# A decoder layer on one core: two query heads side by side in one attention unit for the first two token tiles

## The diff under test

For prompt tiles 1 and 0 a unit now holds two heads of its group side by side in one bank (512 and 256 columns), so these tiles have 8 units each, not 16, and 60 units remain in all. Scores are one matmul of the whole width for each head; one maximum instruction yields both heads' maxima, and one copy moves both heads' transposed tiles; the exponential and the scaling are still one instruction for each head. `FILL` gives the same 128 gate steps in fewer, larger portions. The matmuls of the layer norm's second moment move from units 45 and 47 to 53 and 55, behind the last tile's compressed scores in bank 7, which wait for them no more.

```diff
-LN_MEAN, LN_XC, LN_SQ, LN_VAR, LN_TAKE = (13, 29), (14, 30), (15, 31), (45, 47), (46, 48)
+LN_MEAN, LN_XC, LN_SQ, LN_VAR, LN_TAKE = (13, 29), (14, 30), (15, 31), (53, 55), (54, 56)
-UNITS += [(i, r, g, c) for i in (3, 2, 1, 0) for r in range(G) for c in (1, 2) for g in range(KVH)]
+UNITS += [(i, r, g, c) for i in (3, 2) for r in range(G) for c in (1, 2) for g in range(KVH)]
+UNITS += [(i, r, g, c) for i in (1, 0) for r in range(0, G, 2) for c in (1, 2) for g in range(KVH)]
+def heads_of(n):
+    return 2 if UNITS[n][0] < 2 else 1
+COL = [sum(heads_of(m) for m in range(n)) for n in range(NU + 1)]
-FILL = [(2, 2)] * 6 + [(1, 1)] * 16 + [(2, 1), (2, 1), (2, 0)] * 2 + [(2, 2)] * 10 + [(4, 4), (2, 2), (0, 4)]
+FILL = [(2, 2)] * 6 + [(1, 1)] * 16 + [(2, 2)] * 2 + [(4, 4)] * 6 + [(4, 4), (2, 2), (0, 4)]
...
-                nc.gpsimd.tensor_scalar(w, w, rinv[:, n:n + 1], gate, ALU.mult, ALU.mult).then_inc(scaled, 1)
+                k = width(n) // heads_of(n)
+                for j in range(heads_of(n)):
...
+                    w = probs_at[n % 4][:, j * k:(j + 1) * k]
+                    nc.gpsimd.tensor_scalar(w, w, stats(rinv, n)[:, j:j + 1], gate, ALU.mult, ALU.mult)\
+                        .then_inc(scaled, 1)
...
-                    nc.vector.tensor_reduce(nmax[:, n:n + 1], ps[:, n % 3, 0:width(n)], AX.X, ALU.max, negate=True)\
+                    nc.vector.tensor_reduce(stats(nmax, n), ps[:, n % 3, 0:width(n)]
+                                            .rearrange("p (r w) -> p r w", r=heads_of(n)), AX.X, ALU.max, negate=True)\
...
-                if i == 3:
-                    pe.wait_ge(ln_step, 2)
...
+                if q < 2:
+                    k = w // 2
+                    for j in range(2):
+                        for rows, bk in heads:
+                            nc.tensor.matmul(ps[:, bk, j * k:(j + 1) * k], qT[rows, r + j, q * P:(q + 1) * P],
+                                             kvT[rows, c - 1, 0:k], start=(j == 0), stop=False)
+                    for j in range(2):
+                        for rows, bk in heads:
+                            mm = nc.tensor.matmul(ps[:, bk, (j + 1) * k - P:(j + 1) * k], identb[:, :], causal[:, :],
+                                                  start=False, stop=(j == 1))
+                            if j:
+                                mm.then_inc(s_full, 1)
+                    return
...
+                    for x in range(nr):
+                        for j in range(q + 1):
+                            for rows, pt, v0 in heads:
+                                k0 = (x * (q + 1) + j) * P
+                                mm = nc.tensor.matmul(ps[rows, 6, cols[x]], ktok[:, j, v0:v0 + HD], pt[:, k0:k0 + P],
+                                                      start=False, stop=(c == 2 and j == q and x == nr - 1))
...
-                            pe.wait_ge(pct_ok, 6)
+                            pe.wait_ge(pct_ok, 8)
```

More of the change, by code:

```diff
@@ L169, with stats @@
 TAPS = tap_plan()
+def heads_of(n):
+    return 2 if UNITS[n][0] < 2 else 1
+COL = [sum(heads_of(m) for m in range(n)) for n in range(NU + 1)]
+def stats(t, n):
+    return t[:, COL[n]:COL[n + 1]]
 def place(q):
     return 5 - q if q < 4 else q - 4
-FILL = [(2, 2)] * 6 + [(1, 1)] * 16 + [(2, 1), (2, 1), (2, 0)] * 2 + [(2, 2)] * 10 + [(4, 4), (2, 2), (0, 4)]
+FILL = [(2, 2)] * 6 + [(1, 1)] * 16 + [(2, 2)] * 2 + [(4, 4)] * 6 + [(4, 4), (2, 2), (0, 4)]
 def fill_at(p, place):
@@ L197, in width @@
     q, _, _, c = UNITS[n]
-    return (q + 1) * P if q < 4 else (DB * NCS if c == 0 else PAST + NS)
+    return heads_of(n) * (q + 1) * P if q < 4 else (DB * NCS if c == 0 else PAST + NS)
 def build_layer(nc, x_prompt, x_sample, cache_kv, state_kv_win, state_conv, state_ffn, page_table,
@@ L332, in build_layer @@
         rstd = small("rstd", [P, TT])
-        nmax = small("nmax", [P, NU])
-        esum = small("esum", [P, NU])
-        rinv = small("rinv", [P, NU])
+        nmax = small("nmax", [P, COL[NU]])
+        esum = small("esum", [P, COL[NU]])
+        rinv = small("rinv", [P, COL[NU]])
         gtok = small("gtok", [P, TT, 24])
@@ L786, in _ @@
                 pool.wait_ge(rinv_ok, n + 1)
-                gate = gtok[:, q, c * HEADS + g * G + r:c * HEADS + g * G + r + 1] if q < 4 \
-                    else gsel[:, q - 4, c * KVH + g:c * KVH + g + 1]
-                w = probs_at[n % 4][:, 0:width(n)]
-                nc.gpsimd.tensor_scalar(w, w, rinv[:, n:n + 1], gate, ALU.mult, ALU.mult).then_inc(scaled, 1)
+                k = width(n) // heads_of(n)
+                for j in range(heads_of(n)):
+                    gate = gtok[:, q, c * HEADS + g * G + r + j:c * HEADS + g * G + r + j + 1] if q < 4 \
+                        else gsel[:, q - 4, c * KVH + g:c * KVH + g + 1]
+                    w = probs_at[n % 4][:, j * k:(j + 1) * k]
+                    nc.gpsimd.tensor_scalar(w, w, stats(rinv, n)[:, j:j + 1], gate, ALU.mult, ALU.mult)\
+                        .then_inc(scaled, 1)
                 if n in LN_ADD:
@@ L1064, in _ @@
                         act.wait_ge(pt_full, n - 3)
-                    nc.scalar.activation(probs_at[n % 4][:, 0:width(n)], ps[:, n % 3, 0:width(n)], ACT.Exp,
-                                         bias=nmax[:, n:n + 1], accum_out=esum[:, n:n + 1]).then_inc(exp_ok, 1)
+                    k = width(n) // heads_of(n)
+                    for j in range(heads_of(n)):
+                        nc.scalar.activation(probs_at[n % 4][:, j * k:(j + 1) * k], ps[:, n % 3, j * k:(j + 1) * k],
+                                             ACT.Exp, bias=stats(nmax, n)[:, j:j + 1],
+                                             accum_out=stats(esum, n)[:, j:j + 1]).then_inc(exp_ok, 1)
                 m = n - 4
@@ L1436, in _ @@
                     dve.wait_ge(s_full, n + 1)
-                    nc.vector.tensor_reduce(nmax[:, n:n + 1], ps[:, n % 3, 0:width(n)], AX.X, ALU.max, negate=True)\
+                    nc.vector.tensor_reduce(stats(nmax, n), ps[:, n % 3, 0:width(n)]
+                                            .rearrange("p (r w) -> p r w", r=heads_of(n)), AX.X, ALU.max, negate=True)\
                         .then_inc(nmax_ok, 1)
                 if 1 <= n <= NU:
-                    dve.wait_ge(exp_ok, n)
-                    nc.vector.reciprocal(rinv[:, n - 1:n], esum[:, n - 1:n]).then_inc(rinv_ok, 1)
+                    dve.wait_ge(exp_ok, COL[n])
+                    nc.vector.reciprocal(stats(rinv, n - 1), stats(esum, n - 1)).then_inc(rinv_ok, 1)
                 m = n - 5
@@ L1992, in scores @@
                 if p >= 1:
-                    pe.wait_ge(exp_ok, 2 * p - 1)
+                    pe.wait_ge(exp_ok, COL[2 * p - 1])
                 heads = [(slice(g * HD, (g + 1) * HD), (2 * p + g) % 3) for g in range(KVH)]
+                if q < 2:
[11 more added lines that the diff above has]
+                    return
                 if q < 4:
@@ L2027, in turn @@
             def turn(p):
-                pe.wait_ge(scaled, 2 * p + 2)
+                pe.wait_ge(scaled, COL[2 * p + 2])
                 if p >= 1:
@@ L2052, in values @@
                 if q < 4:
-                    cols = slice(r * P, (r + 1) * P)
+                    nr = heads_of(2 * p)
+                    cols = [slice((r + x) * P, (r + x + 1) * P) for x in range(nr)]
                     if c == 1:
                         pe.wait_ge(pct_ok, 2 * (3 - q) + 2)
[L2056 to L2064, removed]
+                        for x in range(nr):
+                            for g, (rows, _, _) in enumerate(heads):
+                                nc.tensor.matmul(ps[rows, 6, cols[x]], vcp[:, rows],
+                                                 pcT[:, (3 - q) % 2, g * G + r + x, :], start=(x == 0), stop=False)
+                    for x in range(nr):
+                        for j in range(q + 1):
[3 more added lines that the diff above has]
+                                                      start=False, stop=(c == 2 and j == q and x == nr - 1))
+                                if j == q and x == nr - 1:
+                                    mm.then_inc(pv_done, 1)
                     return
@@ L2132, in _ @@
                             .then_inc(ln_var, 1)
-            pe.wait_ge(exp_ok, NU)
+            pe.wait_ge(exp_ok, COL[NU])
             pe.wait_ge(pt_ok, NPAIR)
```

## What the kernel has to compute

```python
def masked_softmax(s, mask):
    s = jnp.where(mask, s.astype(jnp.float32), NEG)
    m = jnp.max(s, -1, keepdims=True)
    e = jnp.where(mask, jnp.exp(s - m), 0.0)
    return e / jnp.maximum(jnp.sum(e, -1, keepdims=True), TINY)
...
    s_s = jnp.einsum('bqgrd,bqgnkd->bqgrnk', q, k_s)...      # selected blocks; here all blocks up to t
    s_w = jnp.einsum('bqgrd,bkgd->bqgrk', q, kw)             # window of 512, so all keys up to t
...
    return (gates[:, :, 0][..., None] * o_c + gates[:, :, 1][..., None] * o_s
            + gates[:, :, 2][..., None] * o_w)

def layernorm(x, g, b):
    mu = jnp.mean(x32, -1, keepdims=True)
    xc = x32 - mu
    var = jnp.mean(xc * xc, -1, keepdims=True)
    return (xc * lax.rsqrt(var + EPS) * g + b)
```

## Where the time went without the edit

| | before |
|---|---|
| median of 3 runs | 934.75 us (934.42 to 936.63) |
| profiled execution, time / span | 935.46 us / 933.7 us |
| TensorE busy | 911.6 us, 98% of the span |
| VectorE, ScalarE, GpSimd busy | 570.7, 406.2, 227.0 us |
| chain that ended last, TensorE's part | 84% |
| exponentials of the attention | 76, the first at 225.7 us, the last at 375.4 us |

### Its profile

The page is one execution under the profiler, slowest core; times in us unless marked ns, Lnnn a source line. Parts: engine busy times, 40 slices in busy tenths (PEclk is TensorE's granted clock), DMA queues, the critical chain, the costliest instruction groups (busy, mean ns, idle before and its releaser), DMA issues.

```text
span 933.7 us, 17788 instructions
## 1 busy us (share of the span) xinstructions
PE 911.6 (98%) x6724; PEld 842.1 (90%) x6724; DVE 570.7 (61%) x1064; ACT 406.2 (44%) x771; POOL 227.0 (24%) x287
## 2 busy tenths in 40 slices
PE   8899999998999999999999999999999999999996
PEld 7899999997888888899889999999999999888885
DVE  6267698997575674577385766766666766123225
ACT  5333363645455444522264555544554544223112
POOL 5863253554433533132000111011111011000000
PEclk9999999999999999999999999999999999999999
DMA  9676543323100001262711323223233222222222
GB/s 270 155 198 208 114 92 85 102 71 81 41 24 1 25 23 47 60 190 78 182 16 50 93 83 90 80 77 90 68 90 90 71 86 93 88 85 91 90 69 102
DMA packets 111763, 85.11 MB, mean 91 GB/s; under 512 B 13587, under 2 KB 98459, under 8 KB 111641
## 3 DMA queue, kind: packets, MB, share of 16 engines
q1 hardware_dynamic: 105317, 66.83, 25.3%
q0 software_dynamic: 4624, 15.19, 6.0%
q10 hardware_dynamic: 1765, 2.32, 0.8%
HBM read 79.24 MB, written 7.18 MB: 93 GB/s over the span
## 4 chain that ended last, share of the span: by engine, by line
PE 84%; DVE 7%; POOL 3%; issue 2%; ACT 1%; DMA 1%; POOLq 0%; DVEq 0%; ACTq 0%
PE ps L1739 23%; PE ps L1741 22%; PE ps L1740 22%; DVE yc L1357 4%; PE ps L2061 2%; PE ps L2038 2%; PE ps L1998 2%; DVE wl L1290 2%; PE ps L2172 1%; PE ps L2174 1%; PE ps L1826 1%; PE ps L2001 1%; PE ps L2004 1%; PE ps L2057 1%; DMA page<-in_state_kv_win_dram 1%
## 5 line engine op out<-in xcount | busy, mean ns | idle before, releaser
L1739 PE MATMUL ps<-z,wh 128*128 128x288 f32 x704 | 209.4, 297 | 0.5 <-DVE z L1620 0.5
L1740 PE MATMUL ps<-z,wh 128*128 128x288 f32 x704 | 208.6, 296 | 0.0
L1741 PE MATMUL ps<-z,wl 128*128 128x288 f32 x704 | 207.9, 295 | 0.0
L1290 DVE TENSOR_TENSOR wl<-raw,wh 128x1024 fp32r<-128x1024 f32 x66 | 86.5, 1312 | 157.1 <-ACT wh L860 157.1
L1739 PE MATMUL ps<-zh,wh 128*128 128x288 f32 (+1 forms) x560 | 175.2, 313 | 3.6 <-ACT g L1054 2.2
L860 ACT CAST wh<-raw 128x1024 fp32r<-128x1024 f32 x66 | 68.5, 1040 | 230.6 <-PE ps L1741 124.0
L1740 PE MATMUL ps<-zl,wh 128*128 128x288 f32 (+1 forms) x560 | 166.3, 297 | 0.0
L1741 PE MATMUL ps<-zh,wl 128*128 128x288 f32 (+1 forms) x560 | 166.0, 296 | 0.0
L1741 PEld LDWEIGHTS ps<-z,wl 128*128 128x128 f32 x704 | 133.4, 189 | 0.0
L1739 PEld LDWEIGHTS ps<-z,wh 128*128 128x128 f32 x704 | 132.7, 189 | 0.6 <-issue 0.6
L1740 PEld LDWEIGHTS ps<-z,wh 128*128 128x128 f32 x704 | 133.0, 189 | 0.0
(11 more groups left out here) (309 smaller groups left out, 1638.0 us busy)
## 6 DMA issues: line engine op xcount, KB each, us to landing
raw<-in_w_up_dram SPq DMA_DIRECT2D x44, 512.0 KB, 3.8
raw<-in_w_in_dram SPq DMA_DIRECT2D x30, 512.0 KB, 4.0
raw<-in_w_down_dram SPq DMA_DIRECT2D x22, 512.0 KB, 3.6
raw<-in_w_out_dram SPq DMA_DIRECT2D x8, 512.0 KB, 3.6
page<-in_cache_kv_dram POOLq DMA_DIRECT2D x16, 192.0 KB, 2.9
x<-in_x_prompt_dram SPq DMA_DIRECT2D x4, 512.0 KB, 6.5
raw<-in_w_in_dram SPq DMA_DIRECT2D x8, 256.0 KB, 3.5
raw<-in_w_attn_out_dram SPq DMA_DIRECT2D x16, 128.0 KB, 2.9
```

What stands on the lines that cost most here:

```text
L1290: nc.vector.tensor_tensor(wl[:, s % 2, 0:n], raw[:, s % 2, 0:n], wh[:, s % 2, 0:n].bitcast(F32), ALU.subtract).then_inc(lo_done, 1)
L1739: nc.tensor.matmul(out, ah, bh, start=start, stop=False)
L1740: nc.tensor.matmul(out, ah, bl, start=False, stop=False)
L1741: return nc.tensor.matmul(out, al, bh, start=False, stop=stop)
```

## A guess before measuring

The prediction took TensorE as the bound: 2.8 us from score and value starts of 8 pairs plus 1.6 us from gate portions and compressed values made 4.4 us, all on the path, giving 930.3 us, range 927.4 to 933.9 us.

## Measured

New time over old: 0.9943, so faster.

| | before | after |
|---|---|---|
| median | 934.42 us (932.28 to 936.63, 9 runs) | 929.37 us (928.04 to 932.83, 9 runs) |
| ratio | | 0.9943, 95% interval 0.9929 to 0.9957 |
| profiled execution, time / span | 935.46 / 933.7 us | 929.37 / 927.7 us |
| first scores of tile 1 to the merge's first matmul | 319.05 to 385.33 us, 66.28 us long | 318.99 to 379.74 us, 60.75 us long |

The account below looks back on a forecast made before the run.

Parts of the forecast that it names:

- TensorE bounds the stage: From 345 to 363 us TensorE is busy all 18.00 us, so only what its own stream sheds counts.
- A score start: Tiles 1 and 0: starting a group of score matmuls costs about 0.20 us, shed for 8 pairs of 16.
- A value start: Tiles 1 and 0: two groups of four value instructions cost 0.15 us more than one of eight, for 8 pairs.
- The third term: Each dropped pair also saves switches into gate portions and the compressed values' restart, similarly 0.2 us by analogy: 1.6 us.
- no new stall: Inside the tiles, longer units lengthen scores-to-weights latency, but doubled portions and engines under half busy prevent new stalls.
- The slower rival: After attention, the late second moment delays the convolution branch's output some 7 us: about 937.5 us; chance of slower 0.12.

## Looking back

### Why the prediction was right, and where its sizes were off

The forecast was 930.3 us by one mechanism: TensorE has no slack in this stage, and half as many groups of matmuls spare the cost of starting them. The measured median is 929.37 us, and the mechanism is the main cause: in the attention of tiles 1 and 0, TensorE's stream took 60.75 us after and 66.28 us before, with the same products and gate steps. With only the groups cut up again, and everything else of the change kept, the kernel took 935.74 us, 1.0009 of the time before (0.9994 to 1.0023), and that stage 68.15 us, 7.40 longer than after: 1.22 us of the 7.40 were waits that the cutting brought, almost all the rest starts. The median lies 0.9 us below the forecast: a gain of 4.4 us was forecast, and it was 5.5 us in the stage and 5.0 us between the medians.

- That TensorE bounds the stage was right, but for its waits for ScalarE's copy of the gate's result: they held it some 0.8 us before and 0.2 us after. With the groups cut up, the fewer maxima, inverses and copies of VectorE and ScalarE stayed, and the gain was gone.
- The starts of score and value groups were sized well. A score start, put at 0.20 us for each of 8 pairs (1.6 us): the scores held 1.73 us less, some 0.1 of it from tile 1's wider matmuls. A value start, put at 0.15 us (1.2 us): the values held 1.40 us less, of which 0.19 is a wait in one group of before (0.56 us where the other groups of four held 0.37), so the starts gave the 1.2. Both sizes came from rows: a group of four against four more directly behind, and two groups of four against one of eight.
- The third term was mis-sized: 1.6 us "by analogy" for the gate portions and the restart of the compressed values. They measured 1.65 and 0.59 us, 2.24 us in all. It was the only term without a row of its own.
- Two items were not in the sum: TensorE waited some 0.6 us less for ScalarE's copy of the gate's result, and the transposes held 0.29 us more. For transposes the merging itself didn't pay: groups of two, four and eight held 0.14, 0.35 and 0.79 us, and why is open. So the stage gave 5.5 us where 4.4 were forecast.
- That the longer units would bring no new stall was nearly right: the trace of after shows no idle time of TensorE in the stage, but its weight loader waited once, 0.21 us, for ScalarE's copy.
- The slower rival, a norm that ends too late for the convolution branch, did not come to pass. VectorE finishes the last reciprocal only after ScalarE has loaded its table, and ScalarE's root waits for it, as its timeline of after shows:

```profile
370.12 1.28 ACT L1142 ACT_TABLE_LOAD   x1
372.38 0.69 ACT L1142 ACTIVATE lnv<-lnv 128x576 f32<-128x576 f32 x1 [0.98 <-DVE lnv L1509]
...
382.60 3.15 ACT L1146 ACTIVATE lnsq<-yc,par 128x576 f32<-128x576 f32 x4
```

That 0.98 us costs nothing: the activation that needs the norm starts 9.5 us after the root's end, behind ScalarE's last copies for the attention and a table load. TensorE then waits for the convolution branch 2.05 us, in both traces. The move itself, done alone in the kernel before, gave 935.38 us (1.0007, 0.9993 to 1.0022), so none of the gain by the median. By the code it makes room in bank 7 for the last tile's compressed scores; the pairing with the norm in its old place was not run.

### What to carry to other kernels

Where TensorE is dense, count groups of matmuls as well as columns: each change to another kind of group held it 0.07 to 0.2 us here, and side-by-side units shed such starts without shedding a product. Not every merging pays: the longer groups of transposes held more, not less. Price each kind of start from the chain's own rows, a group against the same group directly behind another. And keep the filler that stands between dependent groups: with the gate steps gone from behind the scores, a wait of 1.07 us on ScalarE took back most of what fourteen fewer gate portions gave. Where TensorE counts as busy throughout, look at its weight loader too: a wait of 0.2 us showed only there.

### What the runs showed of the hardware

Runs of one kernel are spread over 4 to 5 us, and the granted clock goes with it: six runs of after at a mean granted clock of 0.994 to 0.995 took 928.0 to 929.4 us, three at 0.989 and 0.990 took 931.1 to 932.8 us. It does not make the gain: 25 runs of before, at 0.992 to 0.997, took 932.0 to 936.6 us. Both profiled executions have the same 2.05 us idle before the convolution branch's products, but the clock fell behind it only in that of after. Busy time by stretch of after, and then of before:

```profile
385.00:390.00 5.00, 2.95 (x23) 2.75 (x22) 3.80 (x7) 3.29 (x4) 1.46 (x3) 0.98 0.34 82
390.00:395.00 5.00, 5.00 (x28) 5.00 (x28) 1.26 (x2) 1.05 (x1) 2.63 (x5) 0.68 0.97 351
```

```profile
390.00:395.00 5.00, 2.95 (x23) 2.74 (x22) 4.38 (x8) 3.87 (x5) 0.88 (x2) 1.00 0.31 91
395.00:400.00 5.00, 5.00 (x39) 5.00 (x39) 2.19 (x2) 1.32 (x2) 3.83 (x6) 1.00 0.93 320
...
504.00:508.00 4.00, 4.00 (x24) 3.97 (x23) 0.95 (x2) 1.28 (x1) 0.00 (x0) 0.63 0.00 0
```

In the trace of after, from 389.8 to 393.1 us, matmuls of 288 columns started every 0.24 us, and around it every 0.13 us: the levels of 1.2 and 2.4 GHz. The Trainium skill (TensorE: Matmul & The Clock Gate, section "Wait — 56ns, not 53.3ns?") gives the columns divided by the clock, plus 2.5 ns at the higher level; for 288 columns that is an estimate of 0.240 and 0.123 us, and the trace agrees at the lower level and is some 0.01 us above it at the higher. Fourteen matmuls at the lower level cost that run some 14 x 0.11 = 1.5 us. The run of before had its own fall elsewhere, a granted clock of 0.63 from 504 to 508 us behind 44 transposes of 16 x 16, where after had none. So one pair of spans is uncertain by about as much as a term of the sum (1.2 to 1.6 us), and the length of the attention's stage, 66.28 and 60.75 us at a granted clock of 1.00 in both, is the better evidence.
